# The order of the chunk updates at the seams of a four-layer hybrid model, and when GpSimd starts its sum of squares

## The diff under test

VectorE's updates go in the order 1, 2, 3, 4, 5, 6, 0, 7 instead of 1, 2, 3, 0, 4, 5, 6, 7, and ScalarE's squares follow. Low parts are placed anew between them. Because ScalarE's `xh[:, 7]` is now the only one that is written after chunk 0's update, the copies in `u` are rotated by one place, so that chunk 0 lies last. GpSimd's first add, of the first two squares, waits for two squares instead of four.

```diff
+        def u_slot(c):
+            return (c + 3) % 4
+
         def dve_take_u(dve, s, p, u):
             for o in range(4):
                 dve.wait_ge(sq_done, 8 * s + o + 1)
-                nc.vector.tensor_copy(u[:, o, :], bank(p, o)).then_inc(u_done, 1)
+                nc.vector.tensor_copy(u[:, u_slot(o), :], bank(p, o)).then_inc(u_done, 1)
@@ dve_update
                 if c < 4:
-                    src, d = u[:, c, :], dh[:, c % 2, :]
+                    src, d = u[:, u_slot(c), :], dh[:, c % 2, :]
@@
-                m = ch.then(nc.vector.scalar_tensor_tensor(dh[:, 0, half], u[:, 0, half], gg[:, s:s + 1], rn[:, half], ALU.mult, ALU.mult))
+                m = ch.then(nc.vector.scalar_tensor_tensor(dh[:, 0, half], u[:, u_slot(0), half], gg[:, s:s + 1], rn[:, half], ALU.mult, ALU.mult))
@@
             update(3)
             low(2)
             split_lo(dve, u_split)
+            low(3)
+            update(4)
+            update(5)
+            low(4)
+            update(6)
+            low(5)
             update(0)
-            for c in range(4, DC):
-                dve.wait_ge(h_done, 8 * s + c)
-                update(c)
-                low(c - 1)
-            low(DC - 1)
+            update(7)
+            low(6)
+            low(7)
             dve.sem_inc(evac_v, 1)
@@ act_update
-            for k, c in enumerate((1, 2, 3, 0, 4, 5, 6, 7)):
+            for k, c in enumerate((1, 2, 3, 4, 5, 6, 0, 7)):
@@ pool_h_squares
-            pool.wait_ge(sqh_done, 8 * (s + 1) + 4)
+            pool.wait_ge(sqh_done, 8 * (s + 1) + 2)
             nc.gpsimd.tensor_tensor(ss[:], sq[:, 0, :], sq[:, 1, :], ALU.add).then_inc(ssh_done, 2)
```

## The computation

```python
DEPTH, D_MODEL, SEQ = 4, 1024, 512

def rms_norm(x, g):
    y = x32 * lax.rsqrt(jnp.mean(x32 * x32, axis=-1, keepdims=True) + RMS_EPS)
    return (y * g.astype(jnp.float32)).astype(x.dtype)
...
    for layer in range(DEPTH):
        u = rms_norm(h, norm_g[layer, 0])
        ...  # one of three attention mixers, by layer: u = mixer(u, ...)
        h = h + rms_norm(u, norm_g[layer, 1])
        u = conv_ffn(rms_norm(h, norm_g[layer, 2]), ffn_w_up[layer], ...)
        h = h + rms_norm(u, norm_g[layer, 3])
```

## The kernel as it stood

| | |
|---|---|
| time, median of 3 runs | 2615.09 us (2614.69 to 2615.44) |
| span of the profiled execution | 2614.1 us |
| PE busy | 2551.6 us (98%) |
| DVE busy | 1630.7 us (62%) |
| ACT busy | 1171.1 us (45%) |
| POOL busy | 359.3 us (14%) |
| chain that ended last | PE 90%, DVE 7%, ACT 1%, issue 1% |

### One profiled run, no edit

One profiled execution on the slowest core, in us unless ns is written; L12 is line 12 of the kernel. 1 busy time (PEld: TensorE's weight loads), 2 busy tenths in 40 slices (PEclk: granted clock), 3 DMA queues, 4 the chain that ended last, 5 costly groups with the idle time before them and its releaser, 6 DMA issues.

```text
span 2614.1 us, 38319 instructions
## 1 busy us (share of the span) xinstructions
PE 2551.6 (98%) x13432; PEld 2152.9 (82%) x13432; DVE 1630.7 (62%) x2821; ACT 1171.1 (45%) x1799; POOL 359.3 (14%) x322
## 2 busy tenths in 40 slices
PE   8999999999999999999999999999999999999997
PEld 6999978888878677888878878888779998788886
DVE  6588667664252847667256676673386885766733
ACT  4367544443232845444235554443343774544421
POOL 2011121110010522111010021110010111211100
PEclk9999999999999999999999999999999999999999
DMA  4410023333233022332321123333333001233231
GB/s 156 142 33 1 26 81 97 96 96 98 81 109 97 17 65 89 97 96 90 106 79 62 41 81 103 96 97 97 94 113 105 9 2 49 89 97 97 88 105 48
DMA packets 61907, 210.90 MB, mean 81 GB/s; under 512 B 8528, under 2 KB 10320, under 8 KB 61776
## 3 DMA queue, kind: packets, MB, share of 16 engines
q1 hardware_dynamic: 61776, 209.13, 26.0%
HBM read 207.01 MB, written 2.10 MB: 80 GB/s over the span
## 4 chain that ended last, share of the span: by engine, by line
PE 90%; DVE 7%; ACT 1%; issue 1%; POOL 0%; DMA 0%; SPq 0%; DVEq 0%; ACTq 0%; POOLq 0%
PE psum L304 21%; PE psum L306 21%; PE psum L305 21%; PE psum L1077 6%; PE psum L1065 3%; PE psum L906 3%; PE psum L908 3%; PE psum L907 3%; PE psum L1055 2%; PE psum L1054 2%; DVE xl L477 2%; DVE h L494 2%; PE psum L338 1%; DVE dh L493 1%; PE psum L332 1%
## 5 line engine op out<-in xcount | busy, mean ns | idle before, releaser
L304 PE MATMUL psum<-xh,w_hi 128*128 128x512 f32 x1712 | 667.0, 390 | 0.1
L305 PE MATMUL psum<-xh,w_lo 128*128 128x512 f32 x1712 | 666.1, 389 | 0.0
L306 PE MATMUL psum<-xl,w_hi 128*128 128x512 f32 x1712 | 666.1, 389 | 0.0
L266 DVE TENSOR_TENSOR w_lo<-w_raw,w_hi 128x1024 fp32r<-128x1024 f32 x226 | 280.3, 1252 | 513.5 <-ACT w_hi L260 511.2
L260 ACT ACTIVATE w_hi<-w_raw 128x1024 fp32r<-128x1024 f32 x226 | 236.2, 1057 | 564.9 <-PE psum L306 455.1
L304 PEld LDWEIGHTS psum<-xh,w_hi 128*128 128x128 f32 x1712 | 321.4, 188 | 66.8 <-issue 0.6
L306 PEld LDWEIGHTS psum<-xl,w_hi 128*128 128x128 f32 x1712 | 321.3, 188 | 66.8
L305 PEld LDWEIGHTS psum<-xh,w_lo 128*128 128x128 f32 x1712 | 321.4, 188 | 66.4
L698 DVE TENSOR_TENSOR w_lo<-w_raw,w_hi 128x1024 fp32r<-128x1024 f32 x160 | 209.3, 1308 | 253.7 <-ACT w_hi L694 253.7
L304 PE MATMUL psum<-ah,w_hi 128*128 (+1 forms) x704 | 273.9, 389 | 0.0
L305 PE MATMUL psum<-ah,w_lo 128*128 (+1 forms) x704 | 273.9, 389 | 0.0
(11 more groups left out here) (198 smaller groups left out, 3837.4 us busy)
## 6 DMA issues: line engine op xcount, KB each, us to landing
w_raw<-w_up SPq DMA_DIRECT2D x176, 512.0 KB, 3.6
w_raw<-w_down SPq DMA_DIRECT2D x88, 512.0 KB, 3.6
w_raw<-nsa_in SPq DMA_DIRECT2D x56, 512.0 KB, 3.7
w_raw<-sb_in SPq DMA_DIRECT2D x24, 512.0 KB, 3.7
w_raw<-nsa_out SPq DMA_DIRECT2D x16, 512.0 KB, 3.7
w_raw<-swa_in SPq DMA_DIRECT2D x10, 512.0 KB, 3.7
w_raw<-sb_out SPq DMA_DIRECT2D x8, 512.0 KB, 3.7
w_raw<-swa_out SPq DMA_DIRECT2D x8, 512.0 KB, 3.7
```

Source lines behind the costliest of these rows:

```text
L266: nc.vector.tensor_tensor(w_lo[:, u % RING, :], w_raw[:, u % RING, :], w_hi[:, u % RING, :].bitcast(F32), ALU.subtract).then_inc(split_don ...
L304: nc.tensor.matmul(bank(p, o), wh[:, k, o, :], xhi(k), start=(first and k == 0), stop=False)
L305: nc.tensor.matmul(bank(p, o), wl[:, k, o, :], xhi(k), start=False, stop=False)
L306: mm = nc.tensor.matmul(bank(p, o), wh[:, k, o, :], xlo(k), start=False, stop=(last and k == 1))
```

## Measured

New time over old: 1.0049, so close to no change.

The change makes the kernel slower: 2627.55 us (median of 5 runs, 2627.23 to 2630.03) against 2615.09 us (5 runs beside it, 2614.69 to 2616.01), a ratio of 1.0049 with a 95% interval of 1.0035 to 1.0062. The profiled execution took 2627.23 us, its span is 2625.4 us (before: 2614.1 us). VectorE's busy time rose from 1630.7 to 1646.1 us although it runs the same 2821 instructions, GpSimd's from 359.3 to 366.2 us.

A forecast was written before the change was run, and what follows sets the result against it. TensorE was taken to bound the kernel almost everywhere, VectorE to end the chain at the seams. Collisions of 4.5 us against 2.4, less 0.8 slack, gave 1.3 us late, 9 us over seven seams, taken as 7: 2622 us, range 2606 to 2632.

The forecast's parts named there:

- What bounds the seam: Where the change acts, VectorE ends the chain; up to chunk 6's low part its instruction list is unchanged, only GpSimd contention differs.
- 0.8 us of slack: First seam before: VectorE's part up to chunk 6's low part ended at about 377.5, TensorE took it at 378.27.
- The old 0.91 us stall at chunk 3: TensorE's wait for chunk 3's low part in the seam read; it goes, as chunk 0's update moves out of the way.
- Five collisions: Per seam, VectorE instructions beside GpSimd's adds lose 0.5 to 1.1 us each, 4.5 in all; chunk 6's low part 1.3 late.
- GpSimd's early start with two squares: GpSimd may begin at about 362.6 instead of 367.24, its first adds hitting updates, weight split and low parts of chunks 2, 3.
- one collision of five: A later GpSimd add falls on chunk 0's update, which before ran ahead of GpSimd; each collision costs 0.5 to 1.1 us.
- 9 us, of which part may be hidden, so 7 us: Seven seams, each with chunk 6's low part 1.3 us late, make 9 us; part may be hidden, so 7 is taken.
- The way to the other side: GpSimd's early adds fit into gaps; up to 0.91 + 0.97 us a seam returns, 13 us, 2602 us; faster by over 0.2%: 0.2.

## Afterwards

### Why the prediction was right in its direction and missed in two steps

The change is slower because more of VectorE's instructions with two SBUF operands meet GpSimd's adds, and the main cause is the new place of chunk 0's update. Behind chunk 5's low part it runs while GpSimd adds up squares, its first instruction takes 1.78 us instead of 0.75, and chunk 6's low part, which follows, comes so late that TensorE waits 1.9 us for it in each of seven seams. With GpSimd's first add at four squares the kernel took 2627.7 us with the update in its late place and 2611.3 us with the update put back ahead of chunk 4's. GpSimd's earlier start is the smaller part. In seams where TensorE's clock did not fall, the time from the first mean of the sublayer's output to the sum for the next norm was 28.4 us before, 29.7 after, 29.1 with four squares and the late update, and 27.7 with four squares and the update put back: so with four squares the late update costs 1.3 us a seam, and with the late update the early start costs 0.6. What the update put back would give with GpSimd's first add left at two squares was not run. Without GpSimd's adds the late update is harmless: 2602.0 us, against 2606.9 for the old order without adds.

- *What bounds the seam: the same list of VectorE instructions up to chunk 6's low part, 0.8 us of slack, and the adds as the only difference.* Right. With the adds left out no instruction of that list was stretched in the first seam, in either order; with them the list, taken up to chunk 7's low part, lost 2.6 us before (the prediction read 2.4) and 4.5 after.
- *The old 0.91 us stall at chunk 3 goes.* Right; the trace after has none there, and without adds the new order is 4.9 us faster than the old. A wait of 0.9 us for chunk 4's high part, which the prediction did not have, came in three seams instead.
- *Five collisions, 4.5 us a seam against 2.4 before, so chunk 6's low part 1.3 us late.* The sum was right, in part by luck. In the first seam after, chunk 2's low part lost 1.04 us, the split 1.09, chunk 5's low part 1.08, chunk 0's update 1.03 and the last pair, chunks 6 and 7, 0.28 (1.91 against 1.63): 4.5 us. Six of the seven seams grew by 1.3 to 1.4 us. Two of the places were others than forecast: the updates ahead of the split and chunk 3's low part stayed at 0.69 to 0.75 us; chunk 5's low part and the last pair were hit.
- *Most of the excess was put to GpSimd's early start with two squares, and one collision of five to chunk 0's update.* This step failed. With four squares and the rest of the change the kernel took 2627.7 us, no less than with two. Starting late, GpSimd has squares in store and adds without a break from 370.1 to 377.9 in the first seam, over chunk 5's low part, both instructions of chunk 0's update and chunk 6's low part. A seam at full clock is then only 0.6 us shorter than after, and the longer wait, 2.5 us, let the clock fall in three seams, which took that gain away. In the old order, on the other hand, the early start alone cost 18.3 us (2634.4 us): there it makes chunk 3's low part late, with no slack, and TensorE's clock fell in four of seven seams besides.
- *9 us, of which part may be hidden, so 7 us.* This term was too small. Nothing was hidden: each seam's lateness showed up whole, 11.1 us in the seven seams of the profiled execution, of 12.5 us between the medians. About 1.6 us of it is a cost that the prediction did not have: in the fifth seam TensorE's granted clock fell behind the 1.89 us wait, and that seam took 31.3 us where the others took 29.7.
- *The way to the other side: the adds fit into gaps, up to 13 us come back, 2602 us.* They did not fit into gaps, but its price was right: with the adds left out the new order took 2602.0 us.

The windows of the kernel after around the fifth seam's wait, with the granted clock in the third column from the end:

```profile
1540.00:1548.00 8.00, 6.67 (x30) 5.18 (x28) 7.89 (x9) 3.50 (x7) 5.64 (x4) 1.00 0.00 0
1548.00:1550.00 2.00, 1.44 (x4) 1.21 (x5) 1.57 (x3) 2.00 (x4) 1.31 (x1) 0.74 0.00 0
1550.00:1552.00 2.00, 2.00 (x6) 1.54 (x5) 2.00 (x2) 1.45 (x2) 0.31 (x1) 0.50 0.00 0
1552.00:1554.00 2.00, 2.00 (x9) 1.60 (x9) 1.67 (x2) 0.00 (x0) 0.00 (x0) 0.90 0.72 176
```

Of the other 1.4 us between the medians 1.1 lie between executions of one kernel: the profiled one before was 0.8 us above the median and the profiled one after 0.3 below, so the two are only 11.4 us apart. What the seams of the other executions took is not shown. Some 0.4 us stand at the model's start, where the first sum for a norm came at 35.4 us against 35.0; in the four kernels here that run the same code up to there as the kernel before, it came at 34.6 to 35.4, so some tenths move without any change.

The Trainium skill's page "SBUF — State Buffer", section "Who interferes with whom", says that a VectorE instruction with two SBUF inputs contends with a GpSimd instruction that reads SBUF, as its second input comes through a read interface that both share, and that the contention is an exclusive lock. The traces agree: the first instruction of chunk 0's update went from 0.75 to 1.78 us under an add and stayed at 0.75 with no add beside it, the updates with a PSUM operand kept about 0.75 and 0.69 us throughout, and where VectorE came first, by 0.07 us in the first seam after, GpSimd's add took 1.78 us against 1.29 in the kernel before.

### What to carry to other kernels

Count for every instruction of VectorE on the critical stretch whether both its inputs lie in SBUF, and lay GpSimd's reads over that list: here a whole meeting cost 1.0 to 1.1 us of a 0.7 us instruction, a partial one less, and the updates with a PSUM operand met the adds free of charge (0.75 and 0.69 us). Off-path work moved to where it seems to fill a gap can still be the worst filler if it is the kind that waits; with GpSimd's first add at four squares, chunk 0's update behind chunk 5's low part cost 16.4 us more than ahead of chunk 4's update. Two parts of one change can each cost as much as both (the early start 18.3 us in the old order, the late update with four squares 11.6, both together 12.5), so test each alone, and also with the suspected neighbour left out: that told order (4.9 us faster) from contention (25.5 us) in two runs. And compare a stretch at equal clock besides the times: the 0.6 us a seam that the early start costs in the new order did not show in the medians.

### What the runs showed of the hardware that was not expected

A TensorE wait of about 2 us can cost more than itself. After the 1.89 us wait in the fifth seam the granted clock went to half (1.2 of 2.4 GHz): the four matmuls behind it took 1.74 us instead of 1.21, the next ones 0.63 us instead of 0.39, and the seam 1.6 us more. In the first seam the wait was as long (1.88 us) and the clock stayed at full. With four squares and the late update five seams had a wait of 2.5 us for chunk 6's low part, and the clock fell behind three of them, 1.6 us each.

What a fall costs depends on who sets the pace behind it. In four other seams of the kernel after the clock fell to half behind the wait of 1.85 to 1.94 us at the seam's opening, and they took 29.7 us like those without: TensorE still waited 1.9 us for chunk 6's low part there, and only its wait of 0.9 us for chunk 4's high part was gone. In the new order without adds, where TensorE hardly waits, the same fall in the fifth seam cost 1.0 us (27.3 against 26.3).

The times of the kernels with waits of 1.9 us or more for a low part spread by 2.8 to 5.2 us between executions (2627.2 to 2630.0 after; 2625.4 to 2628.9 with the waits of 2.5 us; 2632.1 to 2637.3 with those of 3.0 us), where the kernel with chunk 0's update put back spread by 1.7 us in 10 runs.
